# Block 2: the value path's compression weights in two transfers of 1 MB

## The diff under test

The transfer of the value weights, 2 MB to four slots, becomes two of 1 MB to two slots each. Each waits only for the earlier owners of its own two slots: the first for `t4` and `t5`, the second for `t6` and `t7`. TensorE waits for the first half ahead of `hidden(1)`, and for the second half ahead of the ninth of the sixteen steps of its first column half. Two small transfers that swap rows (`swap_rows`) used to stand behind `w1k` and `w1v` in SyncE's order; they now stand behind the first and the second half.

```diff
                 for i, kind in enumerate("kv"):
-                    w1 = a[f"cmp_w1_{kind}_2"][l]
-                    unit(f"w1{kind}_{l}", 4, [(None, w1.rearrange("(k p) c -> p k c", p=P))], sem.hid_ps, 2 * l + i + 1)
+                    w1 = a[f"cmp_w1_{kind}_2"][l].rearrange("(k p) c -> p k c", p=P)
+                    if kind == "k":
+                        unit(f"w1k_{l}", 4, [(None, w1)], sem.hid_ps, 2 * l + 1)
+                        continue
+                    for part in range(2):
+                        unit(f"w1v{part}_{l}", 2, [(None, w1[:, LP // 2 * part:LP // 2 * part + LP // 2, :])], sem.hid_ps, 2 * l + 2)
...
-                wv = block_of(f"w1{'kv'[i]}_{l}", pe, CMP_HID)
+                if i == 0:
+                    wv = block_of(f"w1k_{l}", pe, CMP_HID)
+                else:
+                    slot = by_name[f"w1v0_{l}"].slot
+                    wv = WR[:, slot:slot + 4, :].rearrange("p s (k c) -> p (s k) c", c=CMP_HID)
+                    arrived(pe, f"w1v0_{l}")
                 for j in range(2):
                     for k in range(LP):
+                        if i == 1 and j == 0 and k == LP // 2:
+                            arrived(pe, f"w1v1_{l}")
                         last = nc.tensor.matmul(ps[6 + i][:, 64 * j:64 * j + 2 * NCMP], wv[:, k, P * j:P * j + P],
                                                 E[i][:, k, :], start=(k == 0), stop=(k == LP - 1))
...
-        SWAP_AT = {"w1k": (0,), "w1v": (1,), "t16": (2,), "t17": (3,), "t18": (4,), "t19": (5,)}
+        SWAP_AT = {"w1v0": (0,), "w1v1": (1,), "t16": (2,), "t17": (3,), "t18": (4,), "t19": (5,)}
```

## The program it belongs to

```python
def _compress(kv, pos_emb, w1, b1, w2, b2):      # CMP_LEN 32, CMP_STRIDE 16, HEAD_DIM 64, CMP_HIDDEN 256
    ...
    blocks = jnp.concatenate([chunks[:, :, j:j + n_cmp] for j in range(r)], axis=3)
    blocks = (blocks + pos_emb).reshape(b, g, n_cmp, CMP_LEN * d)
    hid = jax.nn.gelu(blocks @ w1 + b1)          # w1: 2048 x 256 float32, 2 MB
    return hid @ w2 + b2

    kc = _compress(k_c, pos_k, w1_k, b1_k, w2_k, b2_k)
    vc = _compress(v_c, pos_v, w1_v, b1_v, w2_v, b2_v)
```

## Where the time went without the edit

| | |
|---|---|
| time, median of 3 runs | 1707.92 us (1707.46 to 1708.91) |
| the profiled execution: its own time | 1710.8 us |
| its span | 1709.0 us |
| mean granted TensorE clock | 0.983 of full speed |
| TensorE matmuls busy | 1652.7 us, 97% of the span |
| VectorE, ScalarE, GpSimd busy | 65%, 42%, 34% of the span |
| share of TensorE in the chain that ended last | 82% |
| transfer of the value weights, `WR<-in_cmp_w_v` | 2 transfers of 2048 KB, 8.4 us from issue to landing |

### Its profile

The page is one execution under the profiler, slowest core; times in us unless marked ns, Lnnn a source line. Parts: engine busy times, 40 slices in busy tenths (PEclk is TensorE's granted clock), DMA queues, the critical chain, the costliest instruction groups (busy, mean ns, idle before and its releaser), DMA issues.

```text
span 1709.0 us, 25412 instructions
## 1 busy us (share of the span) xinstructions
PE 1652.7 (97%) x9539; PEld 1291.1 (76%) x9539; DVE 1114.3 (65%) x1955; ACT 713.3 (42%) x1426; POOL 578.2 (34%) x596
## 2 busy tenths in 40 slices
PE   7988999999999999999999999999999999999997
PEld 4455547478886668899889878887667888888886
DVE  6999756345337665777778655433774587778854
ACT  4233342252226654444444234233664454444322
POOL 1010001231205553544444724110564454444460
PEclk9999999998999999999999999899999999999999
DMA  6314230135311003333333313622000333333321
GB/s 195 68 25 93 56 123 1 28 99 165 93 50 63 2 1 99 96 102 100 99 99 99 102 37 104 184 69 99 14 2 1 99 111 100 99 99 100 100 97 49
DMA packets 195786, 137.68 MB, mean 81 GB/s; under 512 B 34871, under 2 KB 176946, under 8 KB 195666
## 3 DMA queue, kind: packets, MB, share of 16 engines
q1 hardware_dynamic: 189372, 128.86, 26.0%
q10 hardware_dynamic: 6294, 7.22, 1.8%
HBM read 131.00 MB, written 2.10 MB: 78 GB/s over the span
## 4 chain that ended last, share of the span: by engine, by line
PE 82%; DVE 9%; POOL 3%; issue 2%; DMA 2%; ACT 1%; ACTq 0%; SPq 0%; POOLq 0%; DVEq 0%
PE ps L564 14%; PE ps L565 14%; PE ps L566 14%; PE ps L2104 4%; PE ps L2105 4%; PE ps L2106 4%; PE ps L1984 4%; PE ps L2000 4%; PE ps L2015 3%; PE ps L1200 3%; PE ps L894 3%; PE ps L1879 1%; POOL U_LO L2700 1%; DMA WR<-in_cmp_w_v 1%; PE ps L1108 1%
## 5 line engine op out<-in xcount | busy, mean ns | idle before, releaser
L566 PE MATMUL ps<-HT_R,WR_R 128*128 128x512 f32 (+1 forms) x832 | 313.6, 377 | 0.0
L566 PEld LDWEIGHTS ps<-HT_R,WR_R 128*128 128x128 f32 x832 | 157.4, 189 | 32.1
L564 PE MATMUL ps<-HT_R,UP_HI 128*128 128x512 f32 x448 | 177.3, 396 | 0.0
L565 PE MATMUL ps<-HL_MLP,UP_HI 128*128 128x512 f32 x448 | 177.0, 395 | 0.0
L486 DVE TENSOR_TENSOR WR_R<-WR,UP_HI 128x1024 fp32r<-128x1024 f32 x56 | 99.9, 1785 | 103.2 <-ACT UP_HI L480 103.2
L2174 ACT ACTIVATE BIG<-ps 64x512 f32<-64x512 f32 (+3 forms) x124 | 71.7, 579 | 173.0 <-PE ps L566 153.4
L2502 DVE CUSTOM_DVE_ANT_0 ps<-ps,tri 128x512 f32<-128x512 f32 (+1 forms) x192 | 93.1, 503 | 57.8 <-PE ps L1984 57.1
L2674 POOL TENSOR_SCALAR BIG<-BIG,rg,gate 128x512 f32<-128x512 f32 (+3 forms) x128 | 76.3, 607 | 152.1 <-DVE rg L2518 151.8
L2274 ACT ACTIVATE BIG<-ps,mn 128x512 f32<-128x512 f32 (+1 forms) x192 | 100.2, 528 | 62.0 <-DVE mn L2502 54.0
L2700 POOL TENSOR_TENSOR U_LO<-BIG,U_HI 128x768 fp32r<-128x768 f32 (+1 forms) x48 | 120.5, 2531 | 1.9
L894 PE MATMUL ps<-WR,HT 128*128 128x512 f32 (+1 forms) x256 | 115.0, 600 | 1.2 <-ACT BIG L1677 1.2
(11 more groups left out here) (397 smaller groups left out, 4289.4 us busy)
## 6 DMA issues: line engine op xcount, KB each, us to landing
WR<-in_w_up SPq DMA_DIRECT2D x64, 512.0 KB, 4.0
WR<-in_w_down SPq DMA_DIRECT2D x96, 256.0 KB, 3.3
WR<-in_w_in SPq DMA_DIRECT2D x36, 512.0 KB, 5.3
WR<-in_w_out SPq DMA_DIRECT2D x6, 2048.0 KB, 7.9
WR<-in_w_in SPq DMA_DIRECT2D x5, 2048.0 KB, 8.2
WR<-in_w_down SPq DMA_DIRECT2D x16, 512.0 KB, 3.7
WR<-in_cmp_w_k SPq DMA_DIRECT2D x2, 2048.0 KB, 8.2
WR<-in_cmp_w_v SPq DMA_DIRECT2D x2, 2048.0 KB, 8.4
```

The source lines that it names most:

```text
L564: nc.tensor.matmul(out_, w[0], x[0], start=start, stop=False)
L565: nc.tensor.matmul(out_, w[0], x[1], start=False, stop=False)
L566: return nc.tensor.matmul(out_, w[1], x[0], start=False, stop=stop)
```

## A guess before measuring

TensorE was taken to bound the kernel, its chain broken only by the value weights' arrival. Per layer, 1.5 us idle, 5.6 in the value product and 1.0 behind it make 8.1, twice 16.2: 1692 us, range 1688 to 1700.

## Measured

The kernel now needs 1.0% less time.

| | before | after |
|---|---|---|
| time, median of 3 runs | 1707.92 us (1707.46 to 1708.91) | 1691.00 us (1688.78 to 1692.49) |
| the profiled execution: its own time, its span | 1710.8, 1709.0 us | 1691.0, 1689.2 us |
| mean granted TensorE clock | 0.983 | 0.995 |
| TensorE matmuls busy | 1652.7 us | 1634.2 us |
| TensorE idle ahead of the value product, both layers | 3.1 us | 0 |

The ratio is 0.9897, with a 95% interval of 0.9881 to 0.9913: faster by 1.0%.

What follows compares the result with a forecast made beforehand.

Steps and rivals of the forecast that it cites:

- The main cause: the granted clock: Value product, each layer: the idle gap lowers TensorE's clock to 0.50; without it 12.86 us becomes 7.25, saving 5.6 us.
- The bet that the small matmuls hold the clock: Key and value products: the gap, not the small matmuls, lowers the clock, so without the gap it should stay up.
- The rival: Key and value products: fourteen microseconds of small matmuls lower the clock anyway; only two gaps, 3 us, saved, about 1705 us.
- 1.5 idle: Ahead of the value product, each layer: TensorE's 1.5 us wait for the 2 MB weight transfer goes.
- 5.6 in the value product: Value product, first layer: at full clock it takes 7.25 us instead of 12.86, saving 5.6 us.
- 1.0 at the start of the next dense one: Dense product behind the value product, each layer: it no longer starts at half clock, saving some 1.0 us.
- Where the halves land: Value weights: the second 1 MB takes about 5 us, lands inside the key product, needed only a quarter into the value product.

## Looking back

### Why the prediction was right

- **What bound the kernel.** The reading was that TensorE sets the time on both sides, and that only the arrival of the value weights broke its chain: 3.1 us of idle time in two layers. After the change that idle time is gone, nothing new stands in its place (the next dense product followed at once, at 404.82 us), and the time went from 1707.92 to 1691.00 us.
- **The main cause: the granted clock.** The idle gaps of 1.5 us are the small part. The large one is that each gap was followed by a fall of TensorE's clock to 0.50, so that the value product took 12.8 us for the 64 records that the key product did in 7.25. That was read from the trace and then shown both ways. With the gap filled by useless matmuls in the old kernel, its transfer and wait left alone, the time fell by 14.5 us, from 1710.22 for the old kernel measured beside it to 1695.68, and the value product took 7.33 us. With a pause of 1.36 us per layer put into the new kernel, the time was 1706.38 us, only 0.2% below the 1710.22 of the old kernel beside it, and the value product took 12.45 and 13.88 us.
- **The Trainium skill** tells of this in "TensorE: Matmul & The Clock Gate", section "HAM oscillation — how this bites in real kernels": in a kernel where TensorE waited about 3 to 5 us for a DMA between groups of matmuls, each wait sent the array back to half rate, and the next group started cold. The traces here agree in kind and not in size. A wait of 1.49 us was enough, and in the first layer the value product behind it began at 1.00 and fell to 0.50 about a microsecond later.
- **The bet that the small matmuls hold the clock.** The rival was that fourteen microseconds of 62-column matmuls would lower it anyway, for a time of about 1705 us. They do not: both products ran for 14.4 us at 1.00. The key product alone, 7.25 us at 1.00, could only point that way; that the clock would hold for twice as long was a bet.
- **The sum.** Forecast 8.1 us per layer: 1.5 idle, 5.6 in the value product, 1.0 at the start of the next dense one. Measured in the two traces, from the start of the key product to the small matmuls behind the next dense product: 8.1 and 8.2 us, 16.3 in all, against 16.2. The time of 1691.00 lies 1.0 us from the 1692 forecast.
- **Where the halves land.** The second 1 MB was guessed at about 5 us and took 5.5, landing 1.5 us before the value product began. The change has two parts, an early first half and a wait for the second half only inside the product, and either is nearly enough alone here. With TensorE waiting for both halves at the start the kernel took 1689.72 us, and with the first half sent no earlier, 1693.18; the latter leaves 0.2 to 0.3 us of waiting in each layer. The prediction leaned on the early first half as what closes the gap; finer waiting alone closes it but for that rest. One of the four runs without the early half took 1700.07 us, so the early half may also buy safety; that is not shown.
- **What the sum left out.** The two profiled executions are 19.8 us apart, not 16.3. The other 3.5 us lie elsewhere, mostly at three places of the attention where the clock fell in the old kernel's trace and not in the new one's: eight transposes behind one and the same wait of 2.58 us took 1.90 us in the one and 1.04 in the other. What decides it, and whether the change has a part in it, stays open. Little of it is in the measured times, whose medians lie 16.9 us apart, 0.7 more than the sum.

### What to carry to other kernels

Where a short wait of TensorE is followed by the same work at a slower pace, price the wait with the granted clock of what follows it: here 1.5 us of idle time cost 8.1 us with all that followed. The stretch to look at is a product of small matmuls behind the wait, since it did not bring the clock back by itself; the dense product behind it did. If the wait cannot be removed, other TensorE work in its place can keep most of the gain: here it gave 14.5 us.

### What the runs showed of the hardware

- Small matmuls kept the clock that they found. At 1.00, 128 records of 62 columns ran for 14.4 us with no fall. At 0.50 the same kind of records ran for 11 to 14 us without a rise, and full clock came back only in the dense product behind them, 2.2 and 2.4 us into it in the two layers of the kernel before, and about 3.0 us into it in both layers of the new kernel with the pause.
- Gaps of 1.36 to 1.58 us between such products were followed by a fall in all four cases profiled (two layers of the kernel before, two of the new one with the pause). The fall came 1.1 to 1.6 us into the product in three of them, and in the fourth before the product began. Gaps of 0.20 and 0.31 us inside such a product were not followed by one. Nothing between 0.31 and 1.36 us was measured.
- The same wait need not have the same outcome. A wait of 2.58 us at the start of the attention, in each layer of the six traces, was followed by the low clock in 6 of 12 cases.
- The records were paced by TensorE's clock and not by the transfers beside them: with a DMA share of 1.20 and 290 GB/s, 2 us held 20 records at 1.00 and 11 at 0.50.
